# DeltaNet decay factors: biases added in PSUM by one more fp32 matmul, one exponential of 512 columns for four of 128

**Trace summary.** How to read it: one execution, slowest core, us unless ns; L and a number is a source line. 1 busy time by engine, 2 the same in 40 slices (tenths; PEclk the granted TensorE clock), 3 DMA queues, 4 the chain that set the end, 5 groups by cost and what they waited for, 6 DMA issues and landing times.

```text
span 2021.2 us, 41098 instructions; the slowest of 8 cores (2001.4 to 2021.2 us)
## 1 busy us (share of the span) xinstructions
PE 1746.4 (86%) x10572; PEld 967.0 (48%) x10572; DVE 1439.4 (71%) x2650; ACT 1407.7 (70%) x2482; POOL 373.4 (18%) x533
## 2 busy tenths in 40 slices
PE   3788787888888887789888889888797999999998
PEld 2656666565666567434322222222233555565554
DVE  4897795879786876323368887888746888697676
ACT  4787788888978786455679999999834444364343
POOL 2442241334343333110020000011001100010000
PEclk9797787999989998699989999999999999999999
DMA  8411010101010015243180000011079921242221
GB/s 196 86 41 64 18 48 12 53 15 50 3 52 2 23 28 59 64 80 88 52 145 4 1 1 1 1 40 15 12 189 241 198 88 63 96 110 73 85 84 63
DMA packets 67487, 128.42 MB, mean 64 GB/s; under 512 B 26306, under 2 KB 38594, under 8 KB 65220
## 3 DMA queue, kind: packets, MB, share of 16 engines
q1 hardware_dynamic: 42324, 86.43, 14.4%
q0 software_dynamic: 24944, 39.37, 11.5%
HBM read 110.57 MB, written 34.60 MB: 72 GB/s over the span
## 4 chain that ended last, share of the span: by engine, by line
PE 53%; DVE 14%; ACT 13%; issue 11%; DMA 6%; POOL 1%; SPq 1%; DVEq 1%; ACTq 0%; POOLq 0%
PE upps L1226 11%; PE downps L1238 7%; PE pO L1156 6%; PE projps L856 5%; ACT PT L1502 4%; PE slot L1135 4%; PE coreps L958 3%; PE dfps L1074 3%; PE coreps L972 3%; DVE acc L1625 2%; DVE PaP L1803 2%; DMA xr<-xl 2%; DMA turn_in<-kTd 1%; DVE uacc L1865 1%; PE dfv L1095 1%
## 5 line engine op out<-in xcount | busy, mean ns | idle before, releaser
L1502 ACT ACTIVATE PT<-slot 128x1024 bf16<-128x1024 f32 x368 | 343.6, 1050 | 8.2 <-PE slot L1135 7.6
L1554 ACT ACTIVATE uacc<-upps,pp_s 128x384 f32<-128x384 f32 (+1 forms) x264 | 164.4, 634 | 235.2 <-PE upps L1226 225.3
L1865 DVE SCALAR_TENSOR_TENSOR uacc<-upps,pp_s,uacc 128x384 f32<-128x384 f32 (+1 forms) x528 | 270.0, 566 | 21.5 <-ACT uacc L1554 21.3
L1156 PE MATMUL pO<-PT,Vd 128*128 128x512 bf16 (+3 forms) x832 | 243.3, 375 | 20.8 <-DVE raw L1815 19.5
L1625 DVE SCALAR_TENSOR_TENSOR acc<-stg,pp_s,acc 128x512 f32<-128x512 f32 (+1 forms) x252 | 211.2, 850 | 3.9
L856 PE MATMUL projps<-xnT,wbuf 128*128 128x512 bf16 (+2 forms) x832 | 206.4, 397 | 7.0 <-ACT small L1288 2.7
L1803 DVE TENSOR_TENSOR PaP<-PaP,PT 128x1024 bf16<-128x1024 bf16 x240 | 175.5, 731 | 22.5 <-ACT PT L1502 3.2
L1135 PE MATMUL slot<-qTd,kTd 64*128 64x512 bf16 (+3 forms) x832 | 159.5, 375 | 26.2 <-ACT PT L1502 24.1
L1238 PE MATMUL downps<-Wd,act 128*128 128x512 bf16 x704 | 155.7, 382 | 3.7 <-DVE act L1875 3.4
L1226 PE MATMUL upps<-hnT,wup 128*128 128x386 bf16 (+1 forms) x1056 | 155.7, 309 | 2.1 <-DVE uacc L1865 2.1
L958 PE MATMUL coreps<-MR,L 128*128 128x256 f32 x512 | 109.4, 344 | 40.3 <-DVE MR L1669 4.3
(11 more groups left out here) (244 smaller groups left out, 3310.0 us busy)
## 6 DMA issues: line engine op xcount, KB each, us to landing
out<-ht SPq DMA_DIRECT2D x48, 512.0 KB, 4.9
ht<-out SPq DMA_DIRECT2D x32, 512.0 KB, 3.9
xt<-xl SPq DMA_DIRECT2D x21, 512.0 KB, 4.5
xs<-xnT SPq DMA_DIRECT2D x8, 1024.0 KB, 5.0
wbuf<-w_in POOLq DMA_DIRECT2D x56, 128.0 KB, 4.6
xr<-xl SPq DMA_DIRECT2D x13, 512.0 KB, 5.7
Wd<-w_down POOLq DMA_DIRECT2D x22, 256.0 KB, 11.9
wup<-w_up POOLq DMA_DIRECT2D x16, 352.0 KB, 34.9
```

What stands on the lines that cost most here:

```text
L1156: ins = P.matmul(pO[:, m * 512 + off:(m + 1) * 512], lhsT=Vd[:, kb * 512 + hp * 128:kb * 512 + (hp + 1) * 128], rhs=PT[p % NPT][:, m * 512 ...
L1502: A.activation(out=PT[p % NPT][:], in_=slot(("S", p))[:], func=AF.Exp, scale=0.125).then_inc(at_act.sem, 1)
L1554: A.activation(out=uacc[n % 3][w][:, 0:N], in_=up_ps[(2 * n + w) % 6][:, 2:N + 2], func=AF.Identity, scale=pp[:, wc + 2:wc + 3], bias=pp[: ...
L1865: V.scalar_tensor_tensor(out=uacc[n % 3][w][:, 0:N], in0=up_ps[(2 * n + w) % 6][:, j:j + N], scalar=pp[:, wc + j:wc + j + 1], in1=uacc[n % ...
```

**Old kernel.**

| | before |
|---|---|
| median time | 2018.45 us (2015.46 to 2021.44) |
| profiled execution, its time | 2022.81 us |
| its span on the slowest core | 2021.2 us |
| all cores' spans | 2001.4 to 2021.2 us |
| TensorE busy | 1746.4 us, 86% |
| VectorE busy | 1439.4 us, 71% |
| ScalarE busy | 1407.7 us, 70% |
| GpSimd busy | 373.4 us, 18% |
| granted TensorE clock, slowest core | 0.938 |

**Reference program.**

```python
g = jnp.cumsum(chunks(g), axis=-1)
decay = jnp.exp(jnp.where(tril, g[..., :, None] - g[..., None, :], -jnp.inf))
k_beta = k * beta[..., None]
lower = jnp.where(strict, jnp.einsum('bhnid,bhnjd->bhnij', k_beta, k) * decay, 0.0)
...
sol = lax.linalg.triangular_solve(eye + lower, rhs, left_side=True, lower=True,
                                  unit_diagonal=True)
...
intra = jnp.where(tril, jnp.einsum('bhnid,bhnjd->bhnij', q, k) * decay, 0.0)
```

**Modification.** The per-row bias, read from a tile of 16 columns per kind, is added in PSUM by a matmul of the fp32 identity with the four bias columns, each broadcast over 128 columns. It closes the group of matmuls in `ro` and in `r2`, which now wait for the step `sy` that writes the biases. ScalarE makes one exponential of 512 columns with no bias. The planner's durations are changed with it, so the order of the steps on every engine is planned anew. (The bias tile is free again after `ro` and no longer after `E1`.)

```diff
-        step(("ro", c), "pe", 1150, at, [("g", tt), ("sy", tt), ("L0", c - 3)], banks=[("core", [("E1", c)])])
-        step(("E1", c), "act", 1200, at + 0.1, [("ro", c), ("sy", tt), ("L0", c - 3)], table="exp")
+        step(("ro", c), "pe", 1950, at, [("g", tt), ("sy", tt), ("L0", c - 3)], banks=[("core", [("E1", c)])])
+        step(("E1", c), "act", 620, at + 0.1, [("ro", c), ("sy", tt), ("L0", c - 3)], table="exp")
...
-            step(("r2", c), "pe", 1150, a, [("g", tt), ("sy", tt), ("in", c - 2)], banks=[("core", [("E2", c)])])
-            step(("E2", c), "act", 1200, a + 0.2, [("r2", c), ("sy", tt), ("in", c - 2)], table="exp")
+            step(("r2", c), "pe", 1950, a, [("g", tt), ("sy", tt), ("in", c - 2)], banks=[("core", [("E2", c)])])
+            step(("E2", c), "act", 620, a + 0.2, [("r2", c), ("sy", tt), ("in", c - 2)], table="exp")
...
         P.wait_ge(*done("g", c // 4))
+        P.wait_ge(*done("sy", c // 4))
         P.matmul(ps[:, :], lhsT=identb, rhs=negL, start=True, stop=False)
         for h in range(4):
-            ins = P.matmul(ps[:, hs(h)], lhsT=g_of(c, h), rhs=ntrif, start=False, stop=(h == 3))
+            P.matmul(ps[:, hs(h)], lhsT=g_of(c, h), rhs=ntrif, start=False, stop=False)
+        ins = P.matmul(heads(ps[:, :]), lhsT=identf, rhs=each(scale(c, "log_beta", 0, 4)), start=False, stop=True)
         signal(ins, "ro", c)
...
-            A.wait_ge(*done("E1", e))
+            A.wait_ge(*done("ro", e))
...
-        for h in range(4):
-            ins = A.activation(out=E1[c % 3][:, hs(h)], in_=core_bank("ro", c)[:, hs(h)], func=AF.Exp, bias=scale(c, "log_beta", h))
+        ins = A.activation(out=E1[c % 3][:], in_=core_bank("ro", c)[:, :], func=AF.Exp)
         signal(ins, "E1", c)
...
```

More of the change, by code:

```diff
@@ L978, in pe_r2 @@
         P.wait_ge(*done("g", c // 4))
+        P.wait_ge(*done("sy", c // 4))
         P.matmul(ps[:, :], lhsT=identb, rhs=negT, start=True, stop=False)
         for h in range(4):
-            ins = P.matmul(ps[:, hs(h)], lhsT=g_of(c, h), rhs=trif, start=False, stop=(h == 3))
+            P.matmul(ps[:, hs(h)], lhsT=g_of(c, h), rhs=trif, start=False, stop=False)
+        ins = P.matmul(heads(ps[:, :]), lhsT=identf, rhs=each(scale(c, "log_neg", 0, 4)), start=False, stop=True)
         signal(ins, "r2", c)
@@ L1422, in act_E2 @@
             A.wait_ge(*done("in", c - 2))
-        for h in range(4):
-            ins = A.activation(out=E2[c % 2][:, hs(h)], in_=core_bank("r2", c)[:, hs(h)], func=AF.Exp, bias=scale(c, "log_neg", h))
+        ins = A.activation(out=E2[c % 2][:], in_=core_bank("r2", c)[:, :], func=AF.Exp)
         signal(ins, "E2", c)
```

**Estimate beforehand.** In the DeltaNet stage three engines are near 80% busy, TensorE the fullest, none a clean limit. 16 us added less 5 us given back is +11, plus some 4: about +15 us, 2033 us, range 2006 to 2062.

**Outcome.** Change in run time: +0.38%.

The median is 2024.9 us, against 2018.41 us for the kernel before in the same comparison. The ratio is 1.0038, with a 95% interval of 1.0022 to 1.0054: slower by 7.7 us (0.0038 x 2018.4), between 4.4 and 10.9. The profiled execution took 2023.65 us. The forecast was 2033 us, inside 2006 to 2062.

The account below looks back on a forecast made before the run.

Parts of the forecast that it names:

- The direction and the net: DeltaNet stage: net +11 us, some 4 us more for a fuller TensorE, about +15 us; 0.84 for within 2%.
- The new matmul costs 1.0 us of TensorE, 49 us in all: DeltaNet stage: one added fp32 matmul of 512 columns in each of 49 places, 1.0 us each, 49 us.
- A third of it is on the path, 16 us: Of TensorE's added 49 us, a third counts, as for line 915's row-broadcast products: 11.6 of 35 us on the chain.
- ScalarE sheds 27 us and a fifth of it counts, 5 us: In 49 places four exponentials (1.14 us) become one (0.60 us), saving 27 us of ScalarE; perhaps 5 us is given back.
- Each E is ready 0.5 us sooner after its matmuls.: In each of 49 places of the DeltaNet stage, the exponentials' result comes 0.5 us sooner after its matmuls.
- TensorE fills to 691 of 775 us, so it absorbs less, 4 us more: DeltaNet stage: TensorE goes from 642 to 691 of 775 us, 89%; being fuller it absorbs less, some 4 us more.
- The new plan can move the stage by ten microseconds either way: Reordering all four engines can move the DeltaNet stage by ten microseconds either way.
- The strongest opposite case: ScalarE paces the stage: most of 27 us comes off, new matmuls fall into TensorE's 133 idle us; near 1997 us.

**Why the prediction was right, and where it was not.**

The main cause of the measured 7.7 us, as far as runs with an unmoved order show it, is the added fp32 matmul. In the order of before, with the bias matmul alone added and the four exponentials kept (without bias), the kernel was 17.6 us slower. The wide exponential alone gave back 5.0 us. Both together cost 12.3 us (ratio 1.0061). In the order planned anew the same work costs 7.7 us; the intervals of these two overlap (1.0022 to 1.0054 and 1.0040 to 1.0082).

This is one way to split the 7.7 us, and not the only one. The order planned anew, with the work of before, was slower by 7.1 us by itself, and then the changed work added only 0.6. In a third order (1950 ns planned for the matmul step, 900 for the exponential) the changed work was 4.8 us slower than the kernel before and the old work 16.1. So work and order do not add up, and the price of the matmul is shown for the order of before alone.

Point by point:

- **The direction and the net.** Forecast was about 15 us slower, most likely 2033 us; it was 7.7 us, about half. The way and the range held. With the order left alone the loss was 12.3 us (8.1 to 16.5 by its interval), which agrees with the forecast's sum. The rest of the miss goes with the new order, the last point of this list.
- **The new matmul costs 1.0 us of TensorE, 49 us in all.** Measured 1.07 us in `ro` and 1.17 in `r2`, 54.3 us. Sized a little too small. A single set of weights does save something: in the new trace the four narrow products in the same places took 38.0/32 = 1.19 us and the wide one 36.1/32 = 1.13 (core 1). But in `r2` the four already took 19.4/17 = 1.14 us before, and the forecast had read `ro` alone.
- **A third of it is on the path, 16 us.** This came from the share of the chain held by the neighbouring row products, and the price came out near it: with the matmul alone the kernel took 17.6 us more. The leaner exponentials in that run hide some of it. At 0.23 per microsecond of ScalarE their 17.5 us are worth 4 us, an estimate, so the matmul's own price is 18 to 22 us of some 53. That the third fitted was partly luck. In that very run the new matmuls held 2.8% and 2.1% of the chain (core 5), 38 us of 775 and some 70% of their time, and cost about half of that. And the 1.5% was that of one core: over the cores of the kernel before it went up to 2.0%, and on two the products were not among the twelve largest lines.
- **ScalarE sheds 27 us and a fifth of it counts, 5 us.** The exponentials fell from 56.0 to 19.0 + 10.2 = 29.2 us, which is 27 us. Alone, a wide exponential that still had a bias column shed 22 us and gained 5.0 us, 0.23 of it. The fifth fitted within a wide interval (0.05 to 0.41). The forecast did not ask which part of the 0.54 us per place is the width's. About 0.09 us of every instruction is the bias column, so four narrow ones lose 0.36 us by dropping it and the width adds the rest. The Trainium skill says in "ScalarE: Activation LUTs", What ACT_TABLE_LOAD costs, that each per-partition pointer operand adds about 93 ns to an activation. This trace agrees: 0.688 us with the column and 0.597 without, at 512 columns.
- **"Each E is ready 0.5 us sooner after its matmuls."** (E is the result of the exponentials.) This left out that the matmuls end 1.07 us later. ScalarE stood idle for the matmuls just before its exponentials for 9.1 us before and 30.9 us after. The same happened with the order unmoved: there ScalarE was busy for 27 us less between 45 and 820 us (589.4 for 616.6), and its waits for these matmuls rose from 9.1 to 30.2 us. So most of what it was spared turned into waiting for the very matmul that spared it.
- **TensorE fills to 691 of 775 us, so it absorbs less, 4 us more.** The filling failed. On the cores whose traces have all their matmuls it was busy 650 to 652 us in the stretch from 45 to 820 us, against 638 to 642 before. The granted clock of the stretch rose from 0.89 to 0.93 of 2.4 GHz, and the older matmuls shrank. Those of lines 958 and 972 of the kernel before took 109.4 and 106.5 us, and after it 103.9 and 97.0. The Trainium skill says in "TensorE: Matmul & The Clock Gate", What's actually happening, that the engine's clock is set by how busy it has been. The runs agree in part: with the matmul alone, in an unchanged order, the clock of the stage went from 0.88 to 0.90 up to 0.90 to 0.91. The order alone, with the old work, had it at 0.90 to 0.93, and did so with no work added. Whether the 4 us were paid no run tells: the matmul's 18 to 22 us are as near to 16 as to 16 + 4.
- **The new plan can move the stage by ten microseconds either way.** It was named, not put into the sum, and it was as large as that. The old work in the new order was 7.1 us slower. The changed work in the order of before was slower by 12.3 us, and in that of the change by 7.7. These 4.6 us are the larger part of what the forecast was off by, though the two intervals overlap.

The strongest opposite case had been that ScalarE paces the stage, so that the kernel ends near 1997 us. It was wrong: relieved of 22 us with nothing added to TensorE, the kernel gained 5.0.

What stays open is why an order suits one kind of work and not the other. The order of the change has 12 more table loads on ScalarE (117 against 105, 15.4 us), which fits ScalarE's busy time falling by 13 us and not 27. But the loads alone don't decide it: an order with 105 loads made the old work slower by 16.1 us. No run here tells which waits do.

**What to carry to other kernels.**

Moving a term from one engine to another trades at what a microsecond of each is worth at the end, not at its busy time. With no step moved, one of TensorE cost 0.33 to 0.41 us here and one of ScalarE was worth 0.23, so 54 us given for 27 did not pay. Such a price is best measured with one side of the trade alone: the share of the chain was a guide and no more (70% where 33 to 41% was paid), and the price held for one order of the steps. Where the added step feeds the relieved one, as the bias matmul feeds the exponential, look at what the relieved engine will wait for. And where a planner orders the steps from assumed durations, time the work with the old order too: here the orders moved the same work by 7 us and more, as much as the change itself, and in one of the three the changed work was the faster by 11.3 us.

**What the runs showed of the hardware that was not expected.**

- An activation of ScalarE is 0.09 us shorter without a per-partition bias. At 512 columns it is 0.688 against 0.597 us. At 128 columns, back to back, the busy share of one is 36.5/128 = 0.285 us with the bias and 25.1/128 = 0.196 us without it.
- A higher granted clock was no sign of a faster stage. With the old work in the new order the clock of the DeltaNet stage on the slowest core rose from 0.89 to 0.93, TensorE was busy for 22 us less between 45 and 820 us, and the stage ended 6.2 us later.
- An fp32 matmul of 512 columns took little less of TensorE than four of 128 columns with four sets of weights. In one trace, in the same 32 places, it was 36.1/32 = 1.13 us against 38.0/32 = 1.19 (core 1 of the changed kernel). On the slowest core each of its two records lasted 594 ns at the least and 1061 ns at the most.
